# Moving part of a matrix-vector product from VectorE to TensorE in the modulation pieces

### What is the reference?

```python
mod = jax.nn.silu(c) @ w_mod[l] + b_mod[l]          # c: (1, 2048), w_mod: (2048, 12288), all float32
sh1, sc1, g1, sh2, sc2, g2 = jnp.split(mod[:, None, :], N_MOD, axis=-1)

h = rms_norm(x, pre_mix_norm[l]) * (1.0 + sc1) + sh1
proj = h @ w_in[l]
...
x = x + g1 * rms_norm(merged @ w_out[l], post_mix_norm[l])
h = rms_norm(x, pre_ffn_norm[l]) * (1.0 + sc2) + sh2
y = conv_ffn(h, w_ffn_up[l], ...)
x = x + g2 * rms_norm(y, post_ffn_norm[l])
```

### What was edited?

Of the first four modulation pieces TensorE multiplies four steps of eight, of the next twelve the last step of eight, with the weights as the stationary operand and the column of c_silu as the moving one; it accumulates into the same PSUM columns into which sum_mods adds the rest. VectorE has the other steps. A slot comes free when both engines have finished with it. The first step of a group's first piece on TensorE waits until the group ahead has been taken. The 32 later pieces are as before.

```diff
+PE_STEPS = [MOD_STEPS // 2 if n < 2 else 1 if n < 8 else 0 for n, _ in MOD_PIECES]
+DVE_STEPS = [MOD_STEPS - n for n in PE_STEPS]
+STEPS_BEFORE = np.cumsum([0, *DVE_STEPS]).tolist()
+PE_MODS = np.cumsum([n > 0 for n in PE_STEPS]).tolist()
...
                     if old[0] == "mod":
-                        sp.wait_ge(mod_steps, MOD_STEPS * (old[1] + 1))
+                        sp.wait_ge(mod_steps, STEPS_BEFORE[old[1] + 1])
+                        if PE_STEPS[old[1]]:
+                            sp.wait_ge(mod_products, PE_MODS[old[1]])
...
                     for c in range(j * P, MOD_W, width):
                         i = mm(sums[:, at // P + j:at // P + j + 1], mod_acc[:, n % 2, c:c + P], ones[:, 0:1],
-                               start=c < width, stop=c + width >= MOD_W)
+                               start=c < width and not PE_STEPS[last], stop=c + width >= MOD_W,
+                               skip_group_check=PE_STEPS[last] > 0)
                 i.then_inc(mod_summed, 1)
+
+            def multiply_mods(k):
+
+                n, q = MOD_PIECES[k]
+                at, width = MOD_GROUPS[n]
+                w = piece_landed(pe, ("mod", k))
+                if n and q == 0:
+
+                    pe.wait_ge(mod_ready, n)
+                for step in range(DVE_STEPS[k], MOD_STEPS):
+                    kt = q * MOD_STEPS + step
+                    for j in range(width // P):
+                        i = mm(sums[:, at // P + j:at // P + j + 1],
+                               w[:, step * width + j * P:step * width + (j + 1) * P], c_silu[:, kt:kt + 1],
+                               start=q == j == 0 and step == DVE_STEPS[k], stop=False, skip_group_check=True)
+                i.then_inc(mod_products, 1)
...
                 for kind, k in STREAM[n + 1:PLACE[piece]]:
+                    if PE_STEPS[k]:
+                        multiply_mods(k)
                     if last_of_group(k):
                         sum_mods(MOD_PIECES[k][0])
...
             bk, bv = misc_free(pe, M_K), misc_free(pe, M_V)
+            pe.wait_ge(c_ready, 1)
...
-                for step in range(MOD_STEPS):
+                for step in range(DVE_STEPS[k]):
...
-                        dve.wait_ge(mod_steps, MOD_STEPS * k + step - 1)
+                        odd = step == 0 and DVE_STEPS[k - 1] % 2
+                        dve.wait_ge(mod_steps, STEPS_BEFORE[k] + step - 1 + odd)
                         STT(dst, src, c_silu[:, kt:kt + 1], dst, ALU.mult, ALU.add).then_inc(mod_steps, 1)
```

More of the change, by code:

```diff
@@ L240, in block_kernel @@
         mod_steps, mod_summed, mod_ready = sem("mod_steps"), sem("mod_summed"), sem("mod_ready")
+        mod_products = sem("mod_products")
         consts_ready, c_sig, c_ready = sem("consts_ready"), sem("c_sig"), sem("c_ready")
@@ L408, in sum_mods @@
                 at, width = MOD_GROUPS[n]
-                pe.wait_ge(mod_steps, MOD_STEPS * (1 + max(k for k, (g, _) in enumerate(MOD_PIECES) if g == n)))
+                last = max(k for k, (g, _) in enumerate(MOD_PIECES) if g == n)
+                pe.wait_ge(mod_steps, STEPS_BEFORE[last + 1])
                 if n:
```

### What does the profiler show before the change?

One profiled execution on the slowest core, in us unless ns is written; L12 is line 12 of the kernel. 1 busy time (PEld: TensorE's weight loads), 2 busy tenths in 40 slices (PEclk: granted clock), 3 DMA queues, 4 the chain that ended last, 5 costly groups with the idle time before them and its releaser, 6 DMA issues.

```text
span 1118.5 us, 25572 instructions; the slowest of 8 cores (1112.0 to 1118.5 us)
## 1 busy us (share of the span) xinstructions
PE 963.9 (86%) x11598; PEld 818.9 (73%) x11598; DVE 616.2 (55%) x992; ACT 324.4 (29%) x493; POOL 0.6 (0%) x8
## 2 busy tenths in 40 slices
PE   1298879799999999898889989799998888979886
PEld 0255556699645558888788988699998777979886
DVE  4876653577676772324211200467656555579887
ACT  4000011020234433022200000044443433368765
POOL 0000000000000000000000000000000000000000
PEclk9598889799999999999999999899999999868888
DMA  9989898979998999999999799799999999999993
GB/s 287 310 295 326 289 311 301 327 257 342 331 344 283 336 332 339 343 341 345 341 329 332 261 325 329 243 312 337 344 345 344 345 335 333 348 347 341 349 346 151
DMA packets 26547, 357.36 MB, mean 319 GB/s; under 512 B 3011, under 2 KB 3267, under 8 KB 3717
## 3 DMA queue, kind: packets, MB, share of 16 engines
q1 hardware_dynamic: 26439, 355.73, 93.0%
HBM read 355.19 MB, written 0.52 MB: 318 GB/s over the span
## 4 chain that ended last, share of the span: by engine, by line
PE 46%; DMA 37%; DVE 11%; issue 4%; ACT 2%; SPq 0%; DVEq 0%; ACTq 0%
PE bank L393 18%; DMA weight_ring<-w_mod 13%; DMA weight_ring<-w_up 12%; PE bank L541 7%; DMA weight_ring<-w_down 6%; DMA weight_ring<-w_in 6%; PE bank L485 5%; DVE mod_acc L729 5%; PE bank L635 5%; PE bank L661 3%; DVE w_split L1010 3%; ACT w_split L1272 2%; PE bank L462 1%; PE bank L416 1%; PE bank L647 1%
## 5 line engine op out<-in xcount | busy, mean ns | idle before, releaser
L729 DVE SCALAR_TENSOR_TENSOR mod_acc<-weight_ring,c_silu,mod_acc 128x512 f32<-128x512 f32 x352 | 237.1, 745 | 75.5 <-DMA weight_ring<-w_mod 75.4
L1010 DVE TENSOR_TENSOR w_split<-weight_ring,w_split 128x1024 fp32r<-128x1024 f32 x172 | 205.2, 1222 | 114.5 <-ACT w_split L1272 113.0
L393 PE MATMUL bank<-region_x,weight_ring 128*64 128x100 f32 x4608 | 215.6, 255 | 36.1 <-issue 20.6
L393 PEld LDWEIGHTS bank<-region_x,weight_ring 128*64 128x64 f32 x4608 | 208.5, 141 | 42.5 <-issue 33.6
L1272 ACT CAST w_split<-weight_ring 128x1024 fp32r<-128x1024 f32 x172 | 177.3, 1047 | 128.5 <-DMA weight_ring<-w_up 99.4
L661 PE MATMUL bank<-region_v,weight_ring 128*64 128x100 f32 x2752 | 131.6, 254 | 8.5 <-DMA weight_ring<-w_up 5.5
L661 PEld LDWEIGHTS bank<-region_v,weight_ring 128*64 128x64 f32 x2752 | 123.1, 139 | 15.1 <-DMA weight_ring<-w_up 8.2
L635 PE MATMUL bank<-w_split,act_pair 128*128 128x256 f32 x688 | 112.2, 320 | 15.8 <-DVE w_split L1010 15.8
L635 PEld LDWEIGHTS bank<-w_split,act_pair 128*128 128x128 f32 x688 | 100.2, 224 | 23.7 <-DVE w_split L1010 16.6
L541 PE MATMUL bank<-region_x,weight_ring 128*128 128x512 f32 x256 | 111.7, 594 | 0.0
L635 PE MATMUL bank<-w_split,h_pair 128*128 128x256 f32 x688 | 94.0, 290 | 0.0
(11 more groups left out here) (167 smaller groups left out, 642.6 us busy)
## 6 DMA issues: line engine op xcount, KB each, us to landing
weight_ring<-w_mod SPq DMA_DIRECT2D x48, 2048.0 KB, 18.5
weight_ring<-w_up SPq DMA_DIRECT2D x43, 2048.0 KB, 25.2
weight_ring<-w_in SPq DMA_DIRECT2D x32, 2048.0 KB, 22.8
weight_ring<-w_down SPq DMA_DIRECT2D x21, 2048.0 KB, 23.4
weight_ring<-w_out SPq DMA_DIRECT2D x8, 2048.0 KB, 10.2
weight_ring<-w_in_half SPq DMA_DIRECT2D x12, 1024.0 KB, 13.1
weight_ring<-w_a SPq DMA_DIRECT2D x4, 2048.0 KB, 13.3
weight_ring<-w_b SPq DMA_DIRECT2D x4, 2048.0 KB, 9.4
```

What stands on the lines that cost most here:

```text
L393: i = mm(b[r:r + P // 2, at * WIN:(at + 1) * WIN], w[:, kt, n * P + r:n * P + r + P // 2], src(kt), start=kt == 0, stop=kt == kts - 1)
L729: STT(dst, src, c_silu[:, kt:kt + 1], dst, ALU.mult, ALU.add).then_inc(mod_steps, 1)
L1010: TTe(part[:, :, P:2 * P], w, part[:, :, 0:P].bitcast(F32), ALU.subtract).then_inc(split_lo, 1)
```

### How long did it take before?

| | |
|---|---|
| median of 3 runs | 1121.81 us (1121.4 to 1123.56) |
| profiled execution | 1120.31 us |
| its span, slowest core | 1118.5 us |
| PE busy / weight load busy | 963.9 us (86%) / 818.9 us (73%) |
| DVE busy | 616.2 us (55%) |
| DMA, mean over the span | 319 GB/s, 357.36 MB |
| DVE L729 (steps of the modulation) | 237.1 us busy, 352 instructions |
| PE L416 (sums over partitions) | 38.2 us busy, 256 instructions |
| chain that ended last | PE 46%, DMA 37%, DVE 11%, issue 4%, ACT 2% |

### Faster or slower?

New time over old: 1.0187, so slower.

The changed kernel takes 1142.94 us (median of four runs, 1137.69 to 1149.24) against 1122.68 us for the kernel before; the ratio is 1.0187, interval 1.0117 to 1.0256. On another chip the same pair gave 1.0188 (1.0086 to 1.0289). It is slower by about 20 us, more than the prediction's range allows.

The account below looks back on a forecast made before the run. It took DMA stream and compute chain alternating in the first 190 us as the bound. Plus 10 us if the clock stays low, plus 5 if it rises, taken as plus 8.5, gave 1130 us, range 1124 to 1136.

Parts of the forecast that it names:

- the delay of the first 190 us simply stays to the end: Behind the first stretch: TensorE is nearly full from 218 us on, so the delay stays; plus 8.5 us taken in all.
- a rise of the clock: TensorE, first quarter: if its clock rises on the way, the projection starts 3 to 5 us later instead of 9.
- the later quarters: Next three quarters: one 0.67 us step saved, 16 records added behind the last step; 0 to 2 us more in all.
- the stream and a compute chain take turns: First 190 us: only a projection piece's end lets the next be issued, so a later end costs the DMA stream as much.
- VectorE's 19 us: VectorE loses 28 steps of 0.67 us, but the chain gets little: 4.7 us gained in the first quarter.
- The first quarter: TensorE's 64 second-group records wait behind VectorE's last step, 14.2 us at slow clock; projection starts at 65.2 instead of 55.9.
- strongest way to the other side: First-group products keep TensorE's clock high, projection starts near 56.7, shorter VectorE chain closes DMA gaps: 1119 us; chance of faster 0.06.

### Why was the prediction wrong?

It forecast slower, 1130 us in a range of 1124 to 1136; 1142.94 was measured. The direction and the first mechanism held. The step that failed is the last, that the delay of the first 190 us simply stays to the end: by the end of the fourth projection piece the changed kernel was 12.1 us late, which would have been inside the range, but it ended 20 us late. Two smaller terms were also too low, the weight given to a rise of the clock (1.5 us) and the later quarters (2.6 us instead of 0 to 2).

- **What bounds it.** The prediction said that the stream and a compute chain take turns in the first 190 us, and that VectorE's 19 us are worth little. The runs agree: with the products left out, only VectorE's shortened share, the kernel gained 2.1 us (mean of the four cores of one die, as in the other runs on that chip).
- **The first quarter.** It said that the second group's 64 records stand behind VectorE's last step, because their bank is free only when the first group has been taken, and that at 0.22 us each they put the first projection at 65.2 us. Measured: 13.79 us for 64 records and a start at 65.25. This step held to a tenth.
- **The clock.** It gave weight to a rise on the way (plus 5 us instead of plus 10) and took plus 8.5. There was no rise on the way: the granted clock was 0.50 in both windows from 47 to 60 us, with TensorE busy all the time, and all eight cores took 13.78 or 13.79 us for the 64 records. The Trainium skill, in "TensorE: Matmul & The Clock Gate", section "What's actually happening", has the clock go to 2.4 GHz once TensorE is busy. This trace does not agree: 17 us of one-column matmuls on end, the sum included, ran at 1.2 GHz, and at 95 us the clock fell while such matmuls ran.
- **The later quarters.** It put them at 0 to 2 us in all, as "waiting for DMA hides part". This term was too low: it compared the products with VectorE's chain and did not add up TensorE's own row between two projection pieces. With one step in eight of the twelve later pieces on TensorE, and the first four pieces left to VectorE, those four cores took 9.7 us more. That row was then 1.84 + 2.03 + 3.55 + 3.55 us with hardly a pause, and the quarter a loop of TensorE of 36.6 us, against 34.5 and 35.3 us with the products left out. In the full change the delay of the first quarter gives the stream a lead, and only part of that shows: 9.5 us of delay at the first projection become 12.1 at the last matmul of the fourth, on the mean of the cores. These 2.6 us arise in one period of the three (34.2 us before, 36.6 after), where the load into a slot waited for TensorE's products; with idle matmuls in their place, where no product holds a slot, the same period took 38.0 us.
- **"The delay stays."** It did in one execution only: in the first profiled pair the mean core was 12.1 us late at the fourth projection piece and 12.2 at the end. In the other three executions of the changed kernel there, the mean core ended 16.6 to 20.5 us behind that of the kernel before, and in a second pair, on another chip, 16.3 us. So some 3 to 5 us of the mean core and about 8 of the slowest arise behind the first stretch, where the prediction had none; in the second pair of traces four cores lost 8 us more between about 430 and 750 us. The prediction also took one core for all, while the time is that of the slowest.
- **Its strongest way to the other side**, the clock warmed by the first group's products, fell with the clock: it was 1.00 under the first 32 records of products (3.82 us) and 0.50 from 32 us on, until the first projection ran.

**The main cause**: the change moves steps that cost VectorE 0.67 us each to TensorE, where one is four float32 matmuls of one column, eight records, and costs 1.72 us (13.79 us for eight steps) at the 1.2 GHz granted there, or 0.92 at 2.4 GHz; and it puts them in a row with the sums and the projection, on the path that sets the pace of the first stretch. Either half of the change alone cost 8 to 10 us on the four cores compared (7.7 with the first four pieces, 9.7 with the next twelve). The same products without the wait for their bank still cost 10.2 us, so TensorE's work costs without the wait too; how much the wait adds in the full change was not measured on that chip. Idle one-column matmuls in the same places of the kernel before, without any of the change, made it 1.0132 (1.0043 to 1.0222) times as long, +14.9 us on the mean of the cores; the change made it 1.0187 (1.0117 to 1.0256), and +16.3 us on the mean of the cores in the second pair.

What stays open is the last 3 to 8 us. They arise behind the first stretch, vary from core to core and from execution to execution, and also came with the idle matmuls. A granted clock of 0.81 where the kernel before had 0.97 to 1.00 goes along with a part of them: the two slowest cores with the idle matmuls had it from 400 to 500 us, and six of eight cores of the changed kernel in the second pair from 550 to 600 us. But one core lost as much without it, and no run shows whether the change brings it on.

### What carries over to other kernels?

Before work is moved to an engine that looks idle, add up that engine's own row between two points where it is needed, at the clock that it has there: here it waited 2.9 to 4.4 us per later quarter for VectorE (one core of the kernel before) and was given up to 5.4 us of products. In this kernel the matrix-vector product on TensorE, with the weights stationary, had a weight load for every record of a one-column matmul (224 of each); against VectorE's 0.67 us per step it lost at either clock. And where the time is that of the slowest of eight cores, look at several executions and at all cores: one trace put the mean core's loss at 12.2 us, and most of the others at 16 or more.

### What did the runs show of the hardware?

- TensorE's clock did not rise under matmuls of one column here. In 13.79 us of them, with both PE and weight load busy for 7.00 of 7.00 us in the window from 47 us, the granted clock stayed 0.50. A piece of 32 records took 3.82 us at the fast clock and 6.99 at the slow one.
- The clock fell to 0.50 at 95 us while TensorE had been busy for 3.93 of 4.00 and 1.73 of 2.00 us before it, in the two windows from 89 to 95 us.
- On one chip everything behind the first stretch took longer whatever the kernel: from the last wide matmul of the fourth piece to the end 945 to 949 us on the mean of the undisturbed cores of four kernels, against 933 for the kernel before and for the changed one in the first pair. Nearly all of that lies between the fourth projection piece and the end of the forget-gate pieces, 249 to 251 us against 234, where even these cores had a granted clock of 0.81 for 88 to 102 us on their mean, and the first pair's cores never. So differences of a few us between the kernels of that chip are to be read with care.
